# The order of the zp, u and mixing work in the last block of a hybrid decoder layer

## The diff under test

The zp and u units of a group stand one by one behind the tiles B, C, x 0 and x 1, instead of behind the z units. The mixing product stands behind x tile 3 (in the first group behind x tile 2) of its own group, instead of behind tile 0 of the next group; the z units wait until VectorE has read it. The y work of a group (y, y_root, y_scale) follows the next group's units, and that of the last group the first gate units, of which six instead of four stand ahead of wb 0.

```diff
@@ -95,14 +95,17 @@
     for b in range(LAST):
         slots += [("project", b, g, t) for g in range(GROUPS) for t in ("B",) + X_TILES]
     for g in range(GROUPS):
-        slots += [("project", LAST, g, t) for t in ("B", "C") + X_TILES]
+        tiles = [("project", LAST, g, t) for t in ("B", "C") + X_TILES]
+        pooling = [("zp", g, j) for j in range(PT)] + [("u", g, j) for j in range(PT)]
+        for tile, unit in zip(tiles, pooling):
+            slots += [tile, unit]
+        slots += tiles[len(pooling):]
         slots += [("a", g - 1, q) for q in range(4) if g]
         slots += [("z", g, k) for k in range(4)]
-        slots += [("zp", g, j) for j in range(PT)] + [("u", g, j) for j in range(PT)]
     last = GROUPS - 1
-    slots += [("ga", 0), ("gb", 0), ("ga", 1), ("gb", 1), ("wb", 0)] + [("a", last, q) for q in range(4)]
-    slots += [("wb", 1)]
-    for j in range(2, KT):
+    slots += [(kind, j) for j in range(3) for kind in ("ga", "gb")] + [("wb", 0)]
+    slots += [("a", last, q) for q in range(4)] + [("wb", 1), ("wb", 2)]
+    for j in range(3, KT):
         slots += [("ga", j), ("gb", j), ("wb", j)]
     slots += [("wo", h, k) for h in range(2) for k in range(4)]
     slots += [("up", 0), ("up", 1)] + [("gate", h, k) for h in range(2) for k in range(4)]
@@ -149,28 +152,31 @@
             put(tile[2], ("seg", 0, 1))
             put(tile[3], *[("seg_exp", 0, c) for c in range(OC)])
         else:
-            put(tile[0], ("mix", g - 1))
-            put(tile[2], ("y_tr", g - 1))
+            put(tile["B"], ("y", g - 1, 0))
+            put(("zp", g, 0), ("y", g - 1, 1))
+            put(tile["C"], ("y_root", g - 1))
+            put(("zp", g, 1), ("y_scale", g - 1))
+            put(tile[1], ("y_tr", g - 1))
         if g + 1 < GROUPS:
             if g:
                 put(tile["C"], ("rows", g + 1))
             put(("z", g, 2), *[(kind, g + 1, c) for kind in ("seg", "seg_exp") for c in range(OC)])
-        put(tile[0], ("mix_load", g))
+        put(("z", g - 1, 1) if g else tile["B"], ("mix_load", g))
+        put(tile[0], ("mix_split", g))
+        put(tile[3] if g else tile[2], ("mix", g))
         put(("z", 0, 0) if g == 0 else tile[2], ("m", g, 0))
         put(("z", 0, 1) if g == 0 else tile[3], ("m", g, 1))
-        put(("z", g, 0), ("mix_split", g))
         late = [("a", g - 1, q) for q in range(4) if g] + [("z", g, k) for k in range(4)]
         put(late[3], *[("y_off", g, c) for c in range(OC)])
         put(("z", g, 3), ("z_silu", g), *[("y_diag", g, c) for c in range(OC)])
-        put(("zp", g, 0), ("y", g, 0))
-        put(("zp", g, 1), ("y", g, 1))
-        put(("u", g, 0), ("y_root", g))
-        put(("u", g, 1), ("y_scale", g))
-    put(("ga", 1), ("mix", last))
+    put(("ga", 0), ("y", last, 0))
+    put(("gb", 0), ("y", last, 1))
+    put(("ga", 1), ("y_root", last))
+    put(("gb", 1), ("y_scale", last))
     put(("a", last, 3), ("merge", 0))
     for j in range(1, KT):
         put(("wb", j), ("merge", j))
-    put(("gb", 1), ("y_tr", last))
+    put(("gb", 2), ("y_tr", last))
     put(("wb", 3), ("p_parts",))
     put(("ga", 3), ("p_load",))
     put(("ga", 4), ("x2_load",))
@@ -1602,10 +1608,8 @@
 
                 elif kind == "z":
                     g, k = args
-                    if k == 0 and g:
-                        pe.wait_ge(ya_full.sem, ya_full.at(g - 1, GT - 1))
-                    elif k == 0:
-                        pe.wait_ge(acs_rows_full, 1)
+                    if k == 0:
+                        pe.wait_ge(mix_read.sem, mix_read.at(g))
                     token_major(stage, Z_BANK, h_own, OWN0, 2 * k, KT)
                 elif kind == "y_off":
                     g, c = args
@@ -1628,7 +1632,7 @@
                     last.then_inc(y_diag_psum.sem, 1)
                 elif kind == "y_tr":
                     g, = args
-                    pe.wait_ge(mix_read.sem, mix_read.at(g))
+                    pe.wait_ge(z_silu.sem, z_silu.at(g, OC - 1))
                     pe.wait_ge(y_normed.sem, y_normed.at(g, OC - 1))
                     for k in range(GT):
                         for c in range(OC):
@@ -1657,7 +1661,10 @@
                     channel_major(stage, bank[BANK[stage]][:, 0:WIDE], h_own, slice(OWN0 - HALO, T))
                 elif kind == "mix":
                     g, = args
-                    pe.wait_ge(z_silu.sem, z_silu.at(g, OC - 1))
+                    if g:
+                        pe.wait_ge(ya_full.sem, ya_full.at(g - 1, GT - 1))
+                    else:
+                        pe.wait_ge(acs_rows_full, 1)
                     pe.wait_ge(pooled.sem, pooled.at(g, PT - 1))
                     pe.wait_ge(mx_full.sem, mx_full.at(g))
                     for j in range(PT):
```

## What the kernel has to compute

```python
h = rms_norm(x, norm_g[i])
z, xbc, dt_raw, u, z_pool, g_a, g_b = jnp.split(h @ w_in[i], split_idx, axis=-1)
xbc = jax.nn.silu(causal_depthwise_conv(xbc, conv_w[i], conv_b[i]))
x_ssm, b_ssm, c_ssm = jnp.split(xbc, [D_INNER, D_INNER + SSM_GROUPS * D_STATE], axis=-1)
dt = jax.nn.softplus(dt_raw + dt_bias[i])
y_a = ssd_chunked(x_ssm, dt, a_neg, b_ssm, c_ssm)
y_a = y_a + x_ssm * jnp.repeat(d_skip[i], SSM_HEAD_DIM)
y_a = group_rms_norm(y_a * jax.nn.silu(z))          # 4 groups of 512 channels
# pooling: trailing means of 2/4/8/16 positions minus the token, then a 256 x 256 map per group
y_b = causal_multiscale_pool(u, pool_mix_w[i], pool_mix_b[i], pool_scale[i]) * jax.nn.silu(z_pool)
merged = jax.nn.sigmoid(g_a) * (y_a @ w_branch_a[i]) + jax.nn.sigmoid(g_b) * (y_b @ w_branch_b[i])
x = x + merged @ w_out[i]
gate = jax.nn.sigmoid(rms_norm(x, ple_norm_g[i]) @ w_ple_gate[i])
x = x + gate * (p[i] @ w_ple_up[i])
return rms_norm(x, final_g)
```

## The kernel as it stood

| | before |
|---|---|
| median of 3 runs | 894.66 us |
| profiled execution, its own time | 892.83 us |
| its span on the slowest core | 891.1 us |
| spans of the 8 cores | 884.5 to 891.1 us |
| TensorE matmul busy | 859.1 us (96%) |
| VectorE busy | 624.9 us (70%) |
| ScalarE busy | 514.9 us (58%) |
| GpSimd busy | 282.3 us (32%) |
| TensorE's share of the chain that ended last | 77% |

### Its profile

The page is one execution under the profiler, slowest core; times in us unless marked ns, Lnnn a source line. Parts: engine busy times, 40 slices in busy tenths (PEclk is TensorE's granted clock), DMA queues, the critical chain, the costliest instruction groups (busy, mean ns, idle before and its releaser), DMA issues.

```text
span 891.1 us, 12951 instructions; the slowest of 8 cores (884.5 to 891.1 us)
## 1 busy us (share of the span) xinstructions
PE 859.1 (96%) x4732; PEld 737.5 (83%) x4732; DVE 624.9 (70%) x1120; ACT 514.9 (58%) x771; POOL 282.3 (32%) x334
## 2 busy tenths in 40 slices
PE   5899999999999999999999999999999997999996
PEld 4678888777888888888887989888898987999884
DVE  4769988457976657876769669748855925666565
ACT  6576556467655676655655664665456434444474
POOL 2547861001210001220136428715952860000001
PEclk9999999999999999999999999999999998999999
DMA  8864437874446565453463643583464343576652
GB/s 256 253 205 149 166 118 240 245 272 149 170 154 234 175 222 173 148 177 120 144 202 112 244 132 119 163 274 95 143 237 130 119 144 117 151 270 184 191 180 76
DMA packets 50895, 157.14 MB, mean 176 GB/s; under 512 B 4848, under 2 KB 13456, under 8 KB 50832
## 3 DMA queue, kind: packets, MB, share of 16 engines
q1 hardware_dynamic: 48480, 148.94, 51.2%
q10 hardware_dynamic: 2352, 7.37, 2.8%
HBM read 144.72 MB, written 11.57 MB: 175 GB/s over the span
## 4 chain that ended last, share of the span: by engine, by line
PE 77%; DMA 7%; DVE 6%; ACT 6%; issue 3%; SPq 0%; ACTq 0%; DVEq 0%
PE bank L1420 23%; PE bank L1422 22%; PE bank L1421 22%; PE bank L1565 3%; DMA lo_scratch<-w_lo 3%; DMA xrows<-in_x 2%; DMA w_again<-in_units 2%; ACT w_hi L786 1%; PE bank L1626 1%; PE bank L1599 1%; DVE conv_out L1180 1%; DVE m L1250 1%; ACT junk L769 1%; PE bank L1519 1%; PE bank L1520 1%
## 5 line engine op out<-in xcount | busy, mean ns | idle before, releaser
L1420 PE MATMUL bank<-h_hi,w_hi 128*128 128x512 f32 (+2 forms) x920 | 337.7, 367 | 8.7 <-ACT conv_out L875 2.8
L1422 PE MATMUL bank<-h_hi,w_lo 128*128 128x512 f32 (+2 forms) x920 | 330.7, 359 | 0.0
L1421 PE MATMUL bank<-h_lo,w_hi 128*128 128x512 f32 (+2 forms) x920 | 330.1, 359 | 0.0
L740 POOL TENSOR_TENSOR w_lo<-w_raw,w_hi 128x256 fp32r<-128x256 f32 x272 | 234.3, 894 | 215.9 <-ACT w_hi L786 215.7
L1420 PEld LDWEIGHTS bank<-h_hi,w_hi 128*128 128x128 f32 x920 | 175.3, 190 | 33.9 <-ACT conv_out L875 4.2
L1422 PEld LDWEIGHTS bank<-h_hi,w_lo 128*128 128x128 f32 x920 | 175.1, 190 | 25.9
L1421 PEld LDWEIGHTS bank<-h_lo,w_hi 128*128 128x128 f32 x920 | 175.4, 191 | 22.8
L1180 DVE SCALAR_TENSOR_TENSOR conv_out<-cbuf,par,conv_out 128x512 f32<-128x512 f32 x160 | 127.6, 798 | 72.5 <-ACT conv_out L875 67.4
L786 ACT ACTIVATE w_hi<-w_raw 128x1024 fp32r<-128x1024 f32 x114 | 119.9, 1057 | 70.1 <-DMA w_raw<-in_units 69.7
L749 POOL TENSOR_TENSOR h_lo<-xch,h_hi 128x256 fp32r<-128x256 f32 x48 | 42.7, 908 | 236.0 <-ACT h_hi L821 236.0
L881 ACT ACTIVATE conv_out<-conv_out,par 128x512 f32<-128x512 f32 x80 | 57.7, 722 | 80.2 <-DVE conv_out L1184 80.1
(11 more groups left out here) (236 smaller groups left out, 1290.1 us busy)
## 6 DMA issues: line engine op xcount, KB each, us to landing
w_raw<-in_units SPq DMA_DIRECT2D x114, 512.0 KB, 4.3
w_again<-in_units SPq DMA_DIRECT2D x60, 512.0 KB, 3.7
w_lo<-lo_scratch SPq DMA_DIRECT2D x60, 512.0 KB, 5.0
lo_scratch<-w_lo SPq DMA_DIRECT2D x20, 512.0 KB, 5.6
xch<-in_x_channels SPq DMA_DIRECT2D x12, 512.0 KB, 9.9
xrows<-in_x ACTq DMA_DIRECT2D x12, 512.0 KB, 7.2
m<-acs_scratch SPq DMA_DIRECT2D x8, 512.0 KB, 7.7
xin<-in_x SPq DMA_DIRECT2D x4, 512.0 KB, 7.0
```

Of the source, the lines that this page charges most:

```text
L740: last = pool.tensor_tensor(w_lo[s][:, part], w_raw[s][:, part], w_hi[s][:, part].bitcast(F32), ALU.subtract)
L1420: pe.matmul(dst, lh, rh, start=start, stop=False)
L1421: pe.matmul(dst, lh, rl, start=False, stop=False)
L1422: return pe.matmul(dst, ll, rh, start=False, stop=stop)
```

## Forecast, written ahead of the run

The prediction took TensorE, with a few holes, to bound the last block. Some 8.7 us to be had less 4 us of added VectorE load gave 4.7 us less, 890 us, between 884 and 896.

## Measured

Change in run time: +2.8%.

The changed kernel takes 918.67 us (median of 6 runs, 915.82 to 919.77), the kernel before 894.08 us in the same set. The ratio is 1.0284, with a 95% interval of 1.0268 to 1.0299: slower by 24.6 us. The profiled execution took 918.11 us, its span is 916.3 us on core 0.

The account below looks back on a forecast made before the run.

Parts of the forecast that it names:

- TensorE bounds the last block, with a few holes: Last block: TensorE is the bound; largest hole at the last group's end, smaller ones 1.01 us in 460:480, 1.31 in 500:520.
- The gain at the end of the last group: Where the last group's units run out and the gates begin: 5.2 us idle and 2.2 us of clock to be won.
- A further 1.3 us: TensorE's idle time in 500:520, counted as winnable, within some 8.7 us in all.
- The added cost: Pooling passes on VectorE among the tiles: some 3 us reach TensorE in group 0, about 1 us in all later.
- The way to the other side: Tile stretches of all four groups: VectorE fills, 3.5 us lost each, 14 against 8.7 gained, 900 us; slower: chance 0.12.
- The clock: At the last group's end, throttled stretch at granted clock 0.54: 2.2 us lost to the clock, counted as winnable.

## Looking back

### Why the prediction was wrong

The change was forecast to save 4.7 us, to 890 us, with 884 to 896 as the range. It costs 24.6 us. A step between two groups is the distance between their first y_diag matmuls (the product with the decay mask, once in each group), on the slowest core where nothing else is said.

**The main cause.** Each engine takes its items in the order of one list. Items whose inputs come late were put there ahead of work that the next tile waits for: the y work of the group before (its square on ScalarE waited 6.07 us ahead of the silu of tile B, which ran 4.4 us later than it could), and, without a line of it being edited, the load of the decay rows in SyncE's queue (SyncE stood 17.7 us for y_diag, and the weights behind it came late). With the rows load moved behind u 0 and the y work moved one place later, the kernel took 902.95 us, 8.0 us above before instead of 24.6: two thirds of the loss, 16.6 us, lies in these two places. With one edit alone it was 911.64 us (the rows load) and 913.31 us (the y work). As medians of the eight cores the rows load gave 8.5 us in the three steps between groups, the y work 8.0 and both 16.1, so the two parts add up. The edit of the y work moves its root too, with two loads of activation tables of 1.28 us each, from ahead of the silu of tile C to behind it; the share of the square alone was not measured. The converse was shown too: the kernel before, with nothing changed but the y work of three groups put behind tiles B, C and 0, took 925.33 us, 30.4 us more.

**TensorE bounds the last block, with a few holes: right.** In 430:770 of the kernel before it is busy 331.5 us of 340.

**The gain at the end of the last group: right in kind, somewhat smaller.** The prediction counted 5.2 us of idle time and 2.2 us of lower clock there, 7.4 in all. From the last group's y_diag to the end the changed kernel takes 147.4 us; the kernel before takes 166.6, of which 12.9 are pooling units and a mixing product that the changed kernel does earlier, so 153.7: 6.3 us saved (7.3 by the medians of the cores). A further 1.3 us, idle at 500:520 where the next group begins, were to be had as well; they did not come, as that step grew by 8.1 us. The hole at the gates is closed (6.00 and 5.32 of 6 us busy at a clock of 1.00).

**The added cost: the step that failed.** "Two passes are 5.8 us on a full VectorE, of which I expect some 3 us to reach TensorE in group 0, and about 1 us in all in the later groups." Measured: 7.2 us in group 0 (from the start to its y_diag, less the 12.9 us of work that came there) and 8.1 + 10.3 + 5.9 = 24.3 us in the later ones, 31.5 us where some 4 were forecast. The sum of busy time was asked, and not the order of the queues. Where the three later groups begin in the changed kernel VectorE is busy 12.03, 8.41 and 10.82 us of 20, so it was waiting like the others. The prediction had named the ScalarE copy that waits in the middle of the queue as something the change parts from the y work, and did not look at what the y work's own square would stand in front of in its new place. Of SyncE's queue it had nothing.

The Trainium skill, page "TensorE: Matmul & The Clock Gate", section "Architectural detail: the array is 16× 32×32, not 1× 128×128", says of ScalarE and VectorE that "ACT/DVE are strict FIFO". The trace agrees: the silu of tile B, ready at 526.5 us, ran at 530.87, behind a square that had waited 6.07 us.

**The way to the other side: the right sign, another cause.** The prediction named a slower outcome too, with 3.5 us lost in each of four groups as VectorE fills, and 900 us. The losses were 7.2, 8.1, 10.3 and 5.9 us; and moving two waits, with all of VectorE's work kept, gave back 16.6 us.

**The clock.** The prediction took a lower clock only as something to be won at the end. Every new hole has one: after the first, TensorE was granted 0.50 of its clock in four us and 0.71 in the next four. The Trainium skill, page "TensorE: Matmul & The Clock Gate", section "HAM oscillation — how this bites in real kernels", describes a clock that falls while TensorE waits between stretches of matmuls; the trace agrees, with 0.50 after a window in which TensorE was idle 3.48 us of 4.

**What stays open.** The last 8.0 us. In the kernel with both edits group 0 takes 510.3 - 489.5 - 12.9 = 7.9 us more than before up to its y_diag, the later groups 81.0 + 82.2 + 80.7 - 235.0 = 8.9, and the end 6.5 less, 10.3 between the two profiled spans. In each later group TensorE still has three or four waits of 0.2 to 0.8 us, for the conv and silu of a tile and for what VectorE makes of its transpose: 2.6, 2.2 and 2.2 us in all, where the kernel before has 1.6, 0.5 and none. In group 0 the trace of the changed kernel shows ScalarE waiting 7.06 us for the mixing product ahead of the silu of tile 2:

```profile
489.55 0.63 ACT L977 ACTIVATE yb_hi<-yb_val 128x512 fp32r<-128x512 f32 x1 [7.06 <-DVE yb_val L1347]
490.08 1.05 ACT L792 ACTIVATE w_hi<-w_raw 128x1024 fp32r<-128x1024 f32 x1
491.04 0.71 ACT L887 ACTIVATE conv_out<-conv_out,par 128x512 f32<-128x512 f32 x1
```

But with group 0 put back in its old order as well the kernel took 905.92 us: group 0 was as before, and the step to group 1 took 13.7 us more than before (9.0 by the median of the cores, against 1.3 with both edits alone). So the load of pooling, mixing and conv in the stretch of tiles has a price that moves with it. Whether VectorE's amount or again the order of single items sets it was not told apart.

### What to carry to other kernels

When an item is moved in a list that every engine follows, ask on each engine's queue, and on the one that issues the DMAs, what now stands behind it, and whether it will wait there: an item belongs behind work that is ready sooner and ahead of work that is ready later. A load that reuses a buffer waits for that buffer's reader, and a reorder of compute units five places away can put this wait ahead of the reader. A busy share of 60% says little about such a stretch. And compare a step on all the cores before saying that an edit gave nothing there: with the y work moved alone, the slowest core showed a gain of 0.1 and 0.5 us in two groups, the median of the eight 2.5 and 3.0 us.

### What the runs showed that I had not expected

Moving only the y work in the kernel before cost more (30.4 us) than the whole change (24.6 us), although its units kept their order. ScalarE's timeline of the changed kernel has a row to set against it:

```profile
532.20 0.63 ACT L775 ACTIVATE junk<-zs 128x512 bf16<-128x512 f32 x1 [0.35 <-DVE zs L1280]
```

There the square of y 1 waited 0.35 us, as no conv stands between y 0 and y 1 in VectorE's queue and the two ran back to back; with the y work behind B and C in the kernel before it waited 4.37 us, behind C's conv, and two table loads of 1.28 us followed it ahead of the silu of C, for which TensorE waited 7.4 us in three groups. By these rows a tile's conv or a zp unit between the two halves of the y work makes the difference; no run put that to the test by itself. And a second surprise: a load that no line of the diff names held SyncE for 17.7 us.
